# The merge of a two-block network: attention's matrix as one weight unit, two splits moved into the recurrence, and the output projection's operands in their own memory

**Trace summary.** One profiled execution on the slowest core, in us unless ns is written; L12 is line 12 of the kernel. 1 busy time (PEld: TensorE's weight loads), 2 busy tenths in 40 slices (PEclk: granted clock), 3 DMA queues, 4 the chain that ended last, 5 costly groups with the idle time before them and its releaser, 6 DMA issues. The chain is left out here.

```text
span 3535.7 us, 51582 instructions
## 1 busy us (share of the span) xinstructions
PE 3394.4 (96%) x21476; PEld 2776.5 (79%) x21476; DVE 1758.5 (50%) x1948; ACT 1187.6 (34%) x1478; POOL 483.5 (14%) x436
## 2 busy tenths in 40 slices
PE   7999999999999999999999999999998887999998
PEld 5578888888888888887578888887776776878887
DVE  7655243364345554345655243655676444555242
ACT  3632122432222132222632124234663442332122
POOL 1111011021011021011111012000141110111011
PEclk9999999999999999999999999999999998999999
DMA  3223323223232332223232323333222113323232
GB/s 129 63 90 102 99 95 100 79 95 101 92 104 84 98 104 95 95 95 106 64 95 95 98 94 106 119 117 122 93 88 64 40 46 123 108 68 99 95 95 72
DMA packets 314085, 329.54 MB, mean 93 GB/s; under 512 B 22834, under 2 KB 305461, under 8 KB 313397
## 3 DMA queue, kind: packets, MB, share of 16 engines
q1 hardware_dynamic: 307141, 303.39, 26.9%
q0 software_dynamic: 4464, 19.40, 1.6%
q10 hardware_dynamic: 2304, 4.20, 0.3%
HBM read 312.28 MB, written 14.68 MB: 92 GB/s over the span
## 5 line engine op out<-in xcount | busy, mean ns | idle before, releaser
L484 PE MATMUL ps<-xh,wh 128*128 128x512 f32 x2360 | 934.6, 396 | 27.6 <-DVE wl L425 24.2
L484 PE MATMUL ps<-xh,wl 128*128 128x512 f32 x2360 | 922.2, 391 | 0.0
L484 PE MATMUL ps<-xl,wh 128*128 128x512 f32 x2360 | 922.1, 391 | 0.0
L425 DVE TENSOR_TENSOR wl<-raw,wh 128x2048 fp32r<-128x2048 f32 (+2 forms) x287 | 641.1, 2235 | 449.7 <-ACT wh L420 449.1
L420 ACT ACTIVATE wh<-raw 128x2048 fp32r<-128x2048 f32 (+2 forms) x287 | 527.2, 1838 | 713.1 <-PE ps L484 676.6
L484 PEld LDWEIGHTS ps<-xh,wh 128*128 128x128 f32 x2360 | 445.7, 189 | 135.1 <-issue 38.8
L484 PEld LDWEIGHTS ps<-xl,wh 128*128 128x128 f32 x2360 | 445.5, 189 | 96.6 <-issue 5.0
L484 PEld LDWEIGHTS ps<-xh,wl 128*128 128x128 f32 x2360 | 445.1, 189 | 93.8
L484 PE MATMUL ps<-hh,wh 128*128 128x512 f32 x1280 | 498.5, 389 | 1.1 <-DVE wl L425 1.0
L484 PE MATMUL ps<-hh,wl 128*128 128x512 f32 x1280 | 498.0, 389 | 0.0
L484 PE MATMUL ps<-hl,wh 128*128 128x512 f32 x1280 | 497.9, 389 | 0.0
(11 more groups left out here) (420 smaller groups left out, 3602.2 us busy)
## 6 DMA issues: line engine op xcount, KB each, us to landing
raw<-in_mlp_w SPq DMA_DIRECT2D x128, 1024.0 KB, 5.3
raw<-in_ffn_w SPq DMA_DIRECT2D x32, 1024.0 KB, 5.3
raw<-in_w_in SPq DMA_DIRECT2D x31, 1024.0 KB, 5.4
raw<-in_a_w_in SPq DMA_DIRECT2D x20, 1024.0 KB, 5.1
raw<-in_c_w_in SPq DMA_DIRECT2D x12, 1024.0 KB, 5.1
raw<-in_a_w_out SPq DMA_DIRECT2D x16, 640.0 KB, 4.2
raw<-in_b_w_in SPq DMA_DIRECT2D x8, 1024.0 KB, 5.3
raw<-in_xa_wkv SPq DMA_DIRECT2D x8, 1024.0 KB, 5.7
```

What stands on the lines that cost most here:

```text
L425: nc.vector.tensor_tensor(wl[:, p.slot(su), 0:n], raw[:, p.slot(su), 0:n], wh[:, p.slot(su), 0:n], ALU.subtract).then_inc(lower, 1)
L484: last = nc.tensor.matmul(banks[mt][:, 0:st.n], wt[at_, slot, k, mt * P:mt * P + P], ops[oi][at_, kk, 0:st.n], start=k == 0 and su == 0 an ...
```

**Starting point.**

| what | value |
|---|---|
| time, median of 3 (lowest, highest) | 3536.36 us (3530.62, 3538.86) |
| the profiled execution's own time; its span | 3537.46 us; 3535.7 us |
| busy share of TensorE, VectorE, ScalarE, GpSimd | 96%, 50%, 34%, 14% |
| mean granted TensorE clock | 0.985 |
| the chunks of the recurrence | about 2697 to 2933 us of the span |
| attention's 48 matmuls of the merge | 2932.87 to 2944.9 us |
| load of the recurrence's first unit: its stretch in the chain of waits | 12.19 us, from 2938.64 us |
| split of that unit, ScalarE (L420) and VectorE (L425), in the same chain | 1.92 us and 2.29 us |
| GpSimd on a 128x512 tile in the recurrence (L2052) | 1.3 us |
| wait of VectorE for the stores of g from `tmp` (L1370), once | 2.8 us |
| a load of 1 MB of weights, median to landing | 5.3 us |

**Computes.**

```python
D_MODEL = 1024; SEQ = 512; RWKV_DIM = 1024; ATTN_OUT_DIM = 256
def second_block(...):
        y_rwkv = rwkv7_mix(p_r, p_k, p_v, p_wd, p_ad, p_gd, ...)      # a recurrence over time
        y_attn = dilated_mixture(hd(q), hd(k), hd(v))
        merged = (jax.nn.sigmoid(gate_r) * (y_rwkv @ p_rwkv[l].astype(f32))
                  + jax.nn.sigmoid(gate_a) * (y_attn @ p_attn[l].astype(f32)))
        h = h + (merged @ w_out[l].astype(f32)).astype(h.dtype)
        h = h + memory_cross_attention(rmsnorm(h, norm_x_g[l]), rmsnorm(mem, norm_mem_g[l]),
                                       xa_wq[l], xa_wkv[l], xa_wo[l])
        ...
```

**Patch.** Attention's matrix (256 x 1024, 1 MB) becomes one unit: `mattn`, one load, one split, four groups of columns that read it. The recurrence's matrix follows as `merge`, four units. These two stages' first units are no longer split by `split_next`: ScalarE copies their high halves in chunks 1 and 5 of the recurrence, and GpSimd, not VectorE, subtracts the low halves. ScalarE makes all of `rh` at the first group of `mattn`, VectorE makes `rl` behind its groups 1 to 3. The merged tiles are split into `oh` and `ol`, which lie over the gates `gl`, within each group of `merge`, rather than in one go behind the last. The transfers of `kx` and `vx` wait for the end of the output projection, as their memory is now `ol`'s.

```diff
+    oh = at("oh", 0, [P, ND, T], F32R)
+    ol = at("ol", 16, [P, ND, T], F32R)
...
-    stage("merge", None, 8, 1, None, lin(0), rhs="y", kind="merge")
+    stage("mattn", a["p_attn_2"][0], 4, 1, 2, lin(0), rhs="a", kind="mattn")
+    stage("merge", a["p_rwkv_2"][0], 4, 1, 8, lin(0), rhs="r", kind="merge")
     tiles_split("msplit", ND)
-    stage("out2", a["w_out_2"][0], 4, 1, 8, lin(0), rhs="y", kind="fin").gain = G_X
+    stage("out2", a["w_out_2"][0], 4, 1, 8, lin(0), rhs="o", kind="fin").gain = G_X
...
+    def whole(buf, slot):
+        return buf[:, slot].rearrange("p k n -> p (k n)").rearrange("p (k n) -> p k n", k=2)
 
     def sp_stage(sp, st):
         def body(p, first):
+            if st.one_unit:
+                if p.c == 0:
+                    sp.wait_ge(lower, p.unit(0) + 1)
+                    sp.dma_start(whole(raw, p.slot(0)), st.w.rearrange("(k p) n -> p k n", p=P)).then_inc(landed[p.slot(0)], 16)
+                return
...
     def split_next(fn, eng, p, st):
+        if st.one_unit or st.name == "g2" and p.c == 3:
+            return
...
+    EARLY_SPLIT = {1: At(stages["mattn"], 0, 0, 0), 5: At(stages["merge"], 0, 0, 0)}
+
+    def pool_split(pool, p):
+        pool.wait_ge(upper, p.unit(0) + 1)
+        nc.gpsimd.tensor_tensor(wl[:, p.slot(0)], raw[:, p.slot(0)], wh[:, p.slot(0)], ALU.subtract).then_inc(lower, 1)
+
     def act_chunks(act):
...
             for g in range(2):
                 act_z(act, c, g, 0)
+            if c in EARLY_SPLIT:
+                act_split(act, EARLY_SPLIT[c], 0)
             for l in range(1, 6):
                 act_y(act, c, 0, l)
...
     def pool_heads(pool):
         for c in range(NC):
             tok = VT[:, c]
+            if c in EARLY_SPLIT:
+                pool_split(pool, EARLY_SPLIT[c])
             pool.wait_ge(s("hd_scaled"), c + 1)
...
-        pool.wait_ge(s("msplit_y"), ND)
+
+    def pool_kv_back(pool):
+        pool.wait_ge(units, stages["out2"].u0 + 6)
         pool.dma_start(kx[:], kv_spill[:, 0:8]).then_inc(s("kv_back"), 16)
...
+    def dve_mattn(p, b):
         dve = nc.vector
-        if p.j == 0:
+        if p.c == 0:
             dve.wait_ge(s("gates_back_attn"), 64)
...
+            t = p.c * 2 + mt
+            dve.tensor_tensor(mg[:, t], ps[b + mt][:], gl[:, t], ALU.mult).then_inc(evac, 1)
+        dve_rwkv_lower(dve, ((), (0, 1), (2, 3), (4, 5, 6, 7))[p.c])
+        if p.c == 3:
+            dve.wait_ge(lower, stages["merge"].u0 + 3)
...
+    def act_mattn(p):
+        for t in range(ND) if p.c == 0 else ():
             nc.scalar.wait_ge(s("ysplit_y"), NC)
             nc.scalar.activation(c3(rh[:, t]), VT[:, :, t, :], ACT.Copy).then_inc(acted, 1)
 
-    def act_msplit(act):
-        act.wait_ge(units, stages["merge"].u0 + 10)
-        for t in range(ND):
-            act_upper(act, "msplit", t, mg[:, t])
-
-    def dve_msplit(dve):
-        dve.wait_ge(s("x_back"), 16)
-        for t in range(ND):
-            dve_lower_y(dve, "msplit", t, mg[:, t])
+    def dve_merge(p, b):
+        dve = nc.vector
+        if p.c == 0:
+            dve.wait_ge(s("gates_back_rwkv"), 64)
+        for mt in range(2):
+            t = p.c * 2 + mt
+            dve.tensor_tensor(gl[:, ND + t], ps[b + mt][:], gl[:, ND + t], ALU.mult).then_inc(evac, 1)
+        for mt in range(2):
+            t = p.c * 2 + mt
+            dve.wait_ge(evac, p.group() * 2 + 5 + mt)
+            dve.tensor_tensor(mg[:, t], mg[:, t], gl[:, ND + t], ALU.add).then_inc(s("msplit_y"), 1)
+        for mt in range(2):
+            t = p.c * 2 + mt
+            dve.wait_ge(acted, stages["msplit"][1] + t + 3)
+            dve.tensor_tensor(ol[:, t], mg[:, t], oh[:, t], ALU.subtract).then_inc(split, 1)
+        if p.c == 3:
+            dve.wait_ge(s("x_back"), 16)
+
+    def act_merge(p):
+        for mt in range(2):
+            act_upper(nc.scalar, "msplit", 2 * p.c + mt, mg[:, 2 * p.c + mt], to=oh)
```

More of the change, by code:

```diff
@@ L43, in __init__ @@
         self.name, self.w, self.groups, self.upg, self.kb, self.col, self.row0 = name, w, groups, upg, kb, col, row0
+        self.one_unit = kind == "mattn"
         self.rhs, self.kind, self.period, self.swap, self.n, self.only1, self.hook = rhs, kind, period, swap, n, only1, hook
@@ L54, in unit, with first @@
     def unit(self, s):
-        return self.i * self.st.upg + (self.st.u0 + self.c * self.st.upg + s)
+        return self.i * self.st.upg + self.first() + s
+    def first(self):
+        return self.st.u0 + (0 if self.st.one_unit else self.c * self.st.upg)
     def slot(self, s):
-        return (self.st.u0 + self.c * self.st.upg + s) % 2
+        return (self.first() + s) % 2
     def turn(self, s):
-        return self.half_i * self.st.upg + (self.st.u0 + self.c * self.st.upg + s) // 2
+        return self.half_i * self.st.upg + (self.first() + s) // 2
     def group(self):
@@ L280, in stage @@
         st.norm = (count["q"], count["n"] - 1)
-        back = {"x": ND, "h": 16, "y": 5 * st.upg if st.upg == 2 else ND, "m": None, "g": None}[st.rhs]
-        st.need0 = count["t"] - back if (st.hook or st.rhs in "hy") and back else None
+        back = {"x": ND, "h": 16, "y": 5 * st.upg if st.upg == 2 else ND, "m": None, "g": None, "a": None, "r": ND, "o": ND}[st.rhs]
+        st.need0 = count["t"] - back if (st.hook or st.rhs in "hyro") and back else None
         st.s0 = 8 * count["n"]
@@ L290, in stage @@
             st.kind = "last"
-        count["u"] += st.groups * st.upg
+        count["u"] += 1 if st.one_unit else st.groups * st.upg
         count["g"] += st.groups
@@ L377, in weights @@
     def weights(st, j, su):
-        if st.kind == "merge":
-            return (a["p_attn_2"][0], 0, 2, j * 256) if j < 4 else (a["p_rwkv_2"][0], 0, 8, (j - 4) * 256)
         return st.w, st.row0 + su * st.kb, st.kb, st.col(j)
-    srcs = {"x": (xh, xl), "h": (hh, hl), "y": (yh, yl), "m": (mh, ml), "g": (gdh, gdl)}
-    unit_rows = [8 if st.kind != "merge" and st.kb is None else st.kb if st.kb else (2 if c < 4 else 8)
-                 for st in order for c in range(st.groups) for _ in range(st.upg)]
+    srcs = {"x": (xh, xl), "h": (hh, hl), "y": (yh, yl), "m": (mh, ml), "g": (gdh, gdl), "a": (yah, yal), "r": (rh, rl), "o": (oh, ol)}
+    unit_rows = [8 if st.kb is None or st.one_unit else st.kb for st in order for _ in range(1 if st.one_unit else st.groups * st.upg)]
     G2_U0 = stages["g2"].u0
@@ L443, in body @@
                 slot = p.slot(su)
-                kb = st.kb if st.kind != "merge" else (2, 8)[p.c // 4]
+                kb = st.kb
                 pe.wait_ge(lower, p.unit(su) + 3)
@@ L464, in body @@
                     at_ = slice(0, P)
[L465 to L470, removed]
+                    if st.kind == "mattn" and p.c == 0:
+                        pe.wait_ge(s("side_split"), k + 3)
                     if st.kind == "g2":
@@ L473, in body @@
                         at_ = slice(96 * k, P)
-                    if need and (p.c < 1 or st.kind == "merge" and p.c == 4) and not (st.kind == "merge" and p.c < 4):
+                    if need and p.c < 1:
                         pe.wait_ge(split, need(kk))
@@ L483, in body @@
                         for n_, (wt, oi) in enumerate(terms):
-                            last = nc.tensor.matmul(banks[mt][:, 0:st.n], wt[at_, slot, k, mt * P:mt * P + P],
+                            stat_ = wt[at_, slot, k, mt * P:mt * P + P] if not st.one_unit else \
+                                whole(wt, slot)[:, k, p.c * 256 + mt * P:p.c * 256 + mt * P + P]
+                            last = nc.tensor.matmul(banks[mt][:, 0:st.n], stat_,
                                                     ops[oi][at_, kk, 0:st.n],
@@ L487, in body @@
                                                     stop=k == kb - 1 and su == st.upg - 1 and n_ == 2)
-                last.then_inc(units, 1)
+                if st.one_unit and p.c < 3:
+                    last.then_inc(s("attn_merged"), 1)
+                else:
+                    last.then_inc(units, 1)
             if first and st.kind == "vtok":
@@ L629, in body @@
                 early(p)
-            dve.wait_ge(units, p.unit(st.upg - 1) + 3)
+            if st.one_unit and p.c < 3:
+                dve.wait_ge(s("attn_merged"), p.c + 1)
+            else:
+                dve.wait_ge(units, p.unit(st.upg - 1) + 3)
             b = 2 * p.pair()
@@ L2063, in pool_heads @@
         pool.dma_start(x[:], x_spill).then_inc(s("x_back"), 16)
-        pool.wait_ge(s("msplit_y"), ND)
+    def pool_kv_back(pool):
+        pool.wait_ge(units, stages["out2"].u0 + 6)
         pool.dma_start(kx[:], kv_spill[:, 0:8]).then_inc(s("kv_back"), 16)
         pool.dma_start(vx[:], kv_spill[:, 8:16].rearrange("p (t j) n -> p t (j n)", t=2)).then_inc(s("kv_back"), 16)
-    def dve_merge(p, b):
+    def dve_mattn(p, b):
         dve = nc.vector
-        if p.j == 0:
+        if p.c == 0:
             dve.wait_ge(s("gates_back_attn"), 64)
-        if p.j == 4:
```

(11 more changed lines are left out.)

**Estimate beforehand.** TensorE, busy for 96% of the span, was taken as the bound. Gains of 19.1 us, less 2.5 us for splits and 1 us for stores of g, left about 15.5 us: 3521 us, range 3514 to 3528 us.

**After the run.** New time over old: 0.997, so close to no change.

The changed kernel takes 3524.85 us (3522.04 to 3530.98, 7 runs) against 3536.36 us (3530.34 to 3540.39, 7 runs) for the kernel before: a ratio of 0.997, interval 0.9957 to 0.9982. It is faster by 11.5 us by the medians. The profiled execution took 3522.41 us with a span of 3520.7 us, 15.0 us less than the span before.

The account below looks back on a forecast made before the run.

Parts of the forecast that it names:

- The length of that load: Before the recurrence's product: its first full unit, loaded in 12.19 us after attention's small units, causes TensorE's 11.0 us wait.
- The projection's wait: At the output projection: TensorE's 3.5 us wait for low halves goes, with about 1.7 us of lower clock after it.
- The gross sum: Around the merge and projection: two waits and the clock lost after them, 11.0 + 2.9 + 3.5 + 1.7 = 19.1 us.
- The cost of the splits within the recurrence: In two of the recurrence's chunks: ScalarE's added 1.92 us costs 1 to 2 us each, 2.5 us in all.
- GpSimd's subtraction: Within the recurrence: GpSimd's subtraction for the splits mostly falls in its idle time.
- the term for the stores of g: Ahead of the recurrence: two 1 MB loads before the stores of g, whose buffers VectorE already awaits 2.8 us, cost another 1 us.
- The net: Whole kernel: about 15.5 us left of the 19.1 us after the costs, so 3521 us.

**Why the prediction was right, and which of its terms was off.**

- **Main cause.** Loading the recurrence's first 1 MB weight unit early is what pays most. Before, four small units of attention's matrix held the two buffer slots, so this load began only in the middle of attention's matmuls, and TensorE waited 11.0 us and then ran at a granted clock of 0.79 for 14 us. With attention's matrix as one unit both are gone. With the load put back to its late place, and the split that follows it, a wait of 9.8 us returned and the time to the projection grew by 12.1 us, although TensorE's first operands from the recurrence were split 10 us ahead of its start; that kernel took 3533.1 us, 0.9988 of the kernel before run beside it, against 0.997 for the changed one. With the load early and only its split moved out of the recurrence, TensorE did not wait.
- **The length of that load was taken as given.** The prediction read the 12.2 us of the late load as its price and did not ask why it was more than twice the 5.3 us that 1 MB takes at the median. At the same time GpSimd's queue moved 2.62 MB, mostly the reload of `x`. Had the load taken 5.3 us, the wait would have been about 4 us and not 11.0, an estimate from these two durations. No run moved the reload of `x`, so how much that alone would have gained stays open.
- **The projection's wait was a second gain, as predicted.** 3.5 us of waiting and the low clock behind it were to go, 5.2 us together. With the projection's operands alone split in one go again, a wait of 3.3 us and a clock of 0.87 returned, 4.9 us together; that kernel took 3531.3 us, 0.9987 of the kernel before.
- **The gross sum was right.** 19.1 us were forecast for the merge and the projection. From attention's first matmul to the end of the projection the traces show 130.35 us before and 110.83 us after, 19.5 us less.
- **The cost of the splits within the recurrence is not settled.** The prediction counted 1 to 2 us for each of two chunks, 2.5 us in all. ScalarE's 1.91 us copy delays its third group of copies by 0.9 us in each, and with the second split moved out of the recurrence its 0.9 us went. But the recurrence as a whole took 235.9 us before and 235.0 to 239.8 us in five profiles with both splits in it, so its growth by 2.1 us from the one profile before to the one after neither confirms nor refutes the term. GpSimd's subtraction had been put down as mostly hidden in its idle time; it also held VectorE for about 5 us each time, which the prediction did not see.
- **The step that failed was the term for the stores of g.** g is a gate that is stored just ahead of the recurrence; g2 is the product that makes it. The prediction said that two 1 MB loads ahead of these stores on SyncE's queue would cost "another 1 us". The stretch between g2's first matmul and the recurrence's first grew from 17.8 to 22.7 us, 4.9 us, as VectorE waited 9.0 us for stores where it had waited 3.5. The prediction had the loads, but read the wait before as the measure of the damage instead of asking how long 2 MB hold the engines: a load of 1 MB has a median of 5.3 us to landing. With the recurrence's load alone behind the stores VectorE waited 7.5 us and the stretch was 21.2 us; with both behind them it waited for no store, in two profiles that ran g2 at half the clock. So both loads caused the waits; that all 4.9 us would come back at the full clock is not shown. The Trainium skill, "DMA: Bandwidth & Descriptors", section "Queues, rings and completion order", says that each DMA engine takes the descriptors of a queue in ring order; by that rule a store issued behind a load is taken up only behind it. The trace agrees: a store of 256 KB at the head of the chain took 7.82 us to land behind the two loads, where the four stores from `tmp` had a median of 2.8 us before.
- **The net.** Of the forecast 15.5 us the medians show 11.5: 3524.85 us against a forecast of 3521 us, within its range of 3514 to 3528 us. The stores cost 3.9 us more than their term, about the size of what is missing, though the times of one kernel spread by 9 to 10 us. The profiled execution fell by 15.0 us; that this lies so near 15.5 is chance, as 2.4 us of it lie where no matmul or split was changed, and the recurrence varies by more.

**What to carry to other kernels.**

Where two buffers are used in turn, a row of small units ahead of a large one makes the large load late; join the small ones into one unit, and the large load can start a stage earlier, with its split hidden wherever there is slack. Count the wait and the slow matmuls behind it together: here they were 11.0 + 2.9 and 3.5 + 1.7 us. Where a load on such a path takes longer than its size explains, see first what else moves at that time. Before a load is moved earlier, look at what then stands behind it on the same queue and who waits for that: up to 4.9 of the 19.5 us were lost to stores behind two loads of which the first was used only 50 us after its issue.

**What the runs showed that was not expected.**

- **GpSimd's subtraction stopped VectorE.** The 128x2048 subtraction in chunk 1 took GpSimd 4.54 us. An addition on VectorE with both operands in SBUF, 0.69 us long in the kernel before, lasted until GpSimd was done. VectorE in the kernel before, then VectorE and GpSimd in the changed one:

```profile
2749.86 0.69 DVE L1993 TENSOR_TENSOR hf<-hf,i 128x512 f32<-128x512 f32 x1
```

```profile
2753.17 5.25 DVE L2021 TENSOR_TENSOR hf<-hf,i 128x512 f32<-128x512 f32 x1
```

```profile
2753.33 4.54 POOL L1947 TENSOR_TENSOR wl<-raw,wh 128x2048 fp32r<-128x2048 f32 x1
```

  In chunk 5 the same operation took 5.58 us; with the second subtraction moved out of the recurrence it took 0.69 us there. The Trainium skill, "SBUF — State Buffer", section "Who interferes with whom", says that a VectorE instruction with two SBUF inputs contends with a GpSimd instruction that reads SBUF; the trace agrees. In chunk 1 it cost little: VectorE was making the next chunk's triangle and was done at 2758.42 us, and TensorE took it up only at 2763.54 us. In chunk 5 the margin was down to 0.5 us (2873.14 and 2873.63 us). A longer operation, or one step earlier in the chunk, would by these margins have stood on the recurrence's chain; no run tried it.
- **The same code at two clocks.** From 2679 to 2698 us, g2's stage, the granted clock was 0.86 or 0.87 in five profiles (the kernel before, the changed one, the one with the late load, the one with the projection's part undone, and the one with the stores of g ahead of the recurrence's load alone). In the one with the second split moved out of the recurrence it was 0.50, the 1.2 GHz level throughout, though up to there its instructions are the changed kernel's; with all stores ahead it was 0.50 in both profiles, the second read from its own start of g2 at 2681.6 us. TensorE had idled 4.4 to 4.5 us just ahead in every one of them. With the same instructions the stretch to the chunks was 25.2 us at 0.50 and 22.7 us at 0.86: a single profile can be off by 2.5 us at this one place, as much as some of the costs sought here. What decides between the two was not found.
